# A MoE trunk whose last scatter lands on banks that already hold x + gate*sum

**Trace summary.** One profiled execution on the slowest core, in us unless ns is written; L12 is line 12 of the kernel. 1 busy time (PEld: TensorE's weight loads), 2 busy tenths in 40 slices (PEclk: granted clock), 3 DMA queues, 4 the chain that ended last, 5 costly groups with the idle time before them and its releaser, 6 DMA issues.

```text
span 1258.1 us, 15998 instructions
## 1 busy us (share of the span) xinstructions
PE 1143.1 (91%) x6140; PEld 610.9 (49%) x6140; DVE 351.1 (28%) x1120; ACT 306.2 (24%) x547; POOL 9.9 (1%) x44
## 2 busy tenths in 40 slices
PE   5999999997898978999978999997988988999976
PEld 1866448453443543554435747444434434555432
DVE  0495345221211211222114326222111111222123
ACT  1115323221221221222213213222112222222222
POOL 2000000000000000000000000000000000000000
PEclk9899999998998989999989999999888989999998
DMA  9999886999999999999999863999999999999993
GB/s 366 393 416 367 344 353 251 407 423 421 421 421 420 422 421 420 421 422 421 420 421 398 355 262 127 413 405 420 420 421 422 421 420 402 422 421 420 422 420 145
DMA packets 77531, 487.79 MB, mean 388 GB/s; under 512 B 7816, under 2 KB 8968, under 8 KB 23440
## 3 DMA queue, kind: packets, MB, share of 16 engines
q1 hardware_dynamic: 76288, 485.26, 94.0%
q10 hardware_dynamic: 1168, 1.52, 0.3%
HBM read 485.70 MB, written 1.05 MB: 387 GB/s over the span
## 4 chain that ended last, share of the span: by engine, by line
PE 65%; DMA 27%; SPq 3%; DVE 2%; issue 1%; ACT 1%; DVEq 0%; ACTq 0%
DMA ring<-in_moe_w 26%; PE PS L1428 23%; PE PS L1460 7%; PE PS L1370 7%; PE PS L1404 5%; PE PS L1391 4%; PE PS L1475 4%; PE PS L1331 3%; SPq L459 3%; DMA ring<-in_ada_w 2%; PE PS L1557 2%; PE PS L1505 2%; PE PS L1625 1%; PE PS L1368 1%; PE PS L1488 1%
## 5 line engine op out<-in xcount | busy, mean ns | idle before, releaser
L1428 PE MATMUL PS<-ring,xg 128*32 128x512 f32 (+2 forms) x928 | 183.9, 657 | 46.0 <-DMA ring<-in_moe_w 46.0
L1428 PE MATMUL PS<-ring,xn 128*64 128x512 f32 (+2 forms) x960 | 201.8, 610 | 17.5 <-DMA ring<-in_moe_w 17.5
L1460 PE MATMUL PS<-ring,hidT 128*32 128x512 f32 (+2 forms) x944 | 189.1, 596 | 1.4 <-DVE hidT L1117 1.4
L1428 PEld LDWEIGHTS PS<-ring,xg 128*32 128x32 f32 (+2 forms) x928 | 62.2, 138 | 165.5 <-issue 165.5
L1428 PEld LDWEIGHTS PS<-ring,xn 128*64 128x64 f32 (+2 forms) x960 | 68.6, 134 | 137.1 <-issue 137.1
L757 ACT ACTIVATE hid<-PS 128x256 f32<-128x256 f32 x54 | 20.8, 384 | 441.7 <-PE PS L1428 410.4
L1122 DVE SCALAR_TENSOR_TENSOR ypair<-PS,wslot,ypair 128x1024 fp32r<-128x1024 f32 x54 | 69.3, 1283 | 207.1 <-ACT ypair L767 207.1
L1114 DVE TENSOR_TENSOR hid<-PS,hid 128x256 f32<-128x256 f32 x54 | 22.9, 424 | 370.9 <-ACT hid L757 370.9
L1404 PE MATMUL PS<-hot,xh 128*128 128x256 f32 x416 | 114.9, 309 | 0.4 <-ACT xg L743 0.4
L1475 PE MATMUL PS<-ypair,hotT 128*128 128x512 f32 x416 | 106.1, 397 | 0.0
L1404 PE MATMUL PS<-hot,xl 128*128 128x256 f32 x416 | 103.2, 282 | 0.0
(11 more groups left out here) (253 smaller groups left out, 887.2 us busy)
## 6 DMA issues: line engine op xcount, KB each, us to landing
ring<-in_moe_w SPq DMA_DIRECT2D x378, 1024.0 KB, 19.8
ring<-in_ada_w SPq DMA_DIRECT2D x48, 1024.0 KB, 14.6
ring<-in_ev_w_in SPq DMA_DIRECT2D x10, 1024.0 KB, 15.8
ring<-in_ev_w_out SPq DMA_DIRECT2D x4, 1024.0 KB, 12.1
ring<-in_sh_w SPq DMA_DIRECT2D x4, 1024.0 KB, 16.4
ring<-in_od_w_in SPq DMA_DIRECT2D x4, 1024.0 KB, 13.9
ring<-in_od_w_out SPq DMA_DIRECT2D x4, 1024.0 KB, 14.2
xg<-in_moe_w SPq DMA_DIRECT2D x2, 1024.0 KB, 11.5
```

Source lines behind the costliest of these rows:

```text
L1428: ins = M(PS[o:o + rows, 6, :], tokens_in, w13[:, :, k, :], start=(k == 0), stop=(k == KD - 1))
L1460: ins = M(PS[o:o + rows, 4 + h, :], hidT[:, m, o:o + rows], (first_tiles[2].rearrange("p (k n) -> p k n", k=2) if slots[2][0] is None else ...
```

**Starting point.**

- time before, median of 3 runs: 1260.23 us (1259.28 to 1262.11)
- the profiled execution's own time: 1260.37 us
- its span: 1258.1 us
- PE (TensorE matmul) busy: 1143.1 us, 91%
- DVE (VectorE) busy: 351.1 us, 28%
- ACT (ScalarE) busy: 306.2 us, 24%
- HBM read: 485.70 MB, 387 GB/s over the span
- chain of waits: PE / DMA: 65% / 27%

**Reference program.**

```python
for l in range(DEPTH):
    mod = cond @ ada_w[l] + ada_b[l]
    sh1, sc1, g1, sh2, sc2, g2 = split(mod, 6)
    h = modulate(rmsnorm(x, norm1_g[l]), sh1, sc1)
    x = x + g1 * mixer(h)                     # attention + conv in layer 0, pooling in layer 1
    h = modulate(rmsnorm(x, norm2_g[l]), sh2, sc2)
    x = x + g2 * moe_ffn(h, ...)              # routed experts: w * ((silu(h w1) * (h w3)) w2), summed, + shared
return rmsnorm(x, final_g)
```

**Modification.**

- Ahead of the run, TensorE scatters the last group's y, and VectorE replaces the sums in banks 0 to 3 by x + gate * sum (`fold_x`).
- In the run y is weighed and gated in one VectorE step for each half of its columns, kept in f32, and scattered by f32 matmuls in the same trip, upper columns first (`gate_y`, `run_scatter`). The two steps of ScalarE and VectorE that split y, the scatter between the trip's up and down matmuls, the scatter after the loop and the residual step after it are gone.
- The first gather for the run goes behind the last group; the second uses bank 5 and no longer waits until the first has been taken. The turn of the one-hots goes ahead of the up matmuls.
- The run's down tiles come as two half tiles (one row of 1024 per partition), all first halves ahead of all second halves; down matmuls go by row half.
- Sums of squares after the run are taken by half (after layer 1 straight from PSUM); layer 0 copies its banks to x (`keep_x`); the final scaling reads PSUM.
- One counting semaphore stands for each four that gave back ring tiles.

```diff
+            def load_part(l, s, i, e, part, landing):
+                sp.dma_start(ring[:, s, part * (UNIT // 2):(part + 1) * (UNIT // 2)],
+                             (w1, w3, w2)[i][l, bass.ds(e, 1)].rearrange("o (p h k) n -> p h (o k n)", p=P, h=2)[:, part]
+                             ).then_inc(landing, 16)
...
                     for j in range(RUN):
-                        sp.wait_ge(run_up_free[l][j], i + 1)
+                        sp.wait_ge(run_up_free[l], i * RUN + (j + 1))
                         for n in range(2):
                             load_expert(l, 3 * RUN_CELL[j] + n, n, who[j], run_up_landed[l])
-                    for j in range(RUN):
-                        sp.wait_ge(run_down_free[l][j], i + 1)
-                        load_expert(l, 3 * RUN_CELL[j] + 2, 2, who[j], run_down_landed[l])
+                    for part in range(2):
+                        for j in range(RUN):
+                            if part == 0:
+                                sp.wait_ge(run_down_free[l], i * RUN + (j + 1))
+                            load_part(l, 3 * RUN_CELL[j] + 2, 2, who[j], part, run_down_landed[l][part])
...
+            def square_sums_by_half(n, trips=None):
+                load_table(ACT.Sqrt)
+                for c in range(TC):
+                    if n == 2:
+                        act.wait_ge(x_upper_added, c + 1)
+                    else:
+                        act.wait_ge(piece_scattered[1][c], trips)
+                    own.step(nc.scalar.activation(xn[:, c, 512:D], x[:, c, 512:D] if n == 2 else PS[:, 2 * c + 1, :],
+                                                  ACT.Square, scale=float(D) ** -0.5, accum_out=upper_sum[:, c:c + 1]))
...
+                for c in range(TC):
+                    if n == 2:
+                        act.wait_ge(x_added, TC * (n - 1) + c + 1)
+                    else:
+                        act.wait_ge(piece_scattered[1][TC + c], trips)
+                    own.step(nc.scalar.activation(xn[:, c, 0:512], x[:, c, 0:512] if n == 2 else PS[:, 2 * c, :],
+                                                  ACT.Square, scale=float(D) ** -0.5, accum_out=stat[:, c:c + 1]))
+                    own.wait()
+                    nc.scalar.activation(stat[:, 2 + c:3 + c], stat[:, c:c + 1], ACT.Sqrt, bias=upper_sum[:, c:c + 1]
+                                         ).then_inc(rms_ready, 1)
...
+            def fold_x(l):
+                dve.wait_ge(gate_ready, 3 * l + 3)
+                dve.wait_ge(groups_scattered, l + 1)
+                for n in range(2 * TC):
+                    own.step(V.tensor_tensor(residue(n), PS[:, n, :], gates[:, 1, n % 2 * 512:(n % 2 + 1) * 512], ALU.mult))
+                for n in range(2 * TC):
+                    own.wait(own.n - (2 * TC - 1) if n == 0 else None)
+                    own.step(V.tensor_tensor(PS[:, n, :], residue(n), x[:, n // 2, n % 2 * 512:(n % 2 + 1) * 512], ALU.add))
+
+            def keep_x(l, trips):
+                for n, (h, c) in enumerate((h, c) for h in (1, 0) for c in range(TC)):
+                    cols = slice(h * 512, (h + 1) * 512)
+                    dve.wait_ge(piece_scattered[l][n], trips)
+                    V.tensor_copy(x[:, c, cols], PS[:, 2 * c + h, :]).then_inc(x_upper_added if h else x_added, 1)
...
+            def gate_y(f, i):
+                for h in (1, 0):
+                    cols = slice(h * 512, (h + 1) * 512)
+                    dve.wait_ge(run_upper_filled[f.layer] if h else f.down_filled, i + (1 if h else NG + 1))
+                    V.scalar_tensor_tensor(out=y[:, cols], in0=PS[:, 4 + h, :], scalar=wslot[:, 0:1],
+                                           in1=gates[:, 1, cols], op0=ALU.mult, op1=ALU.mult
+                                           ).then_inc(run_upper_gated[f.layer] if h else f.y_split, 1)
...
+                fold_x(l)
                 trips = dve.value_load(ctl[0:1, 0:1], min_val=1, max_val=TRIPS - 2)
                 with dve.Fori(0, trips) as i:
                     entries = run_entries(i + 1)
+                    slot_weights(f, i + NG, RUN)
                     hidden(f, i + NG)
-                    slot_weights(f, i + NG, RUN)
                     dve.wait_ge(f.turn_filled, i + (NG + 1))
                     one_hot_run(f, entries)
-                    y_low(f, i + NG)
-                dve.wait_ge(f.gather_taken, trips * 2 + (2 * NG + 1))
-                residual(l, 1, lambda c: dve.wait_ge(half_scattered, l + 1) if c == 0
-                         else dve.wait_ge(f.scattered, trips + NG))
+                    gate_y(f, i)
+                if l == 0:
+                    keep_x(l, trips)
...
+            def run_scatter(f, i):
+                l = f.layer
+                for h in (1, 0):
+                    if h:
+                        pe.wait_ge(run_upper_gated[l], i + 1)
+                    else:
+                        pe.wait_ge(f.y_split, i + (NG + 1))
+                    for c in range(TC):
+                        M(PS[:, 2 * c + h, :], hotT[:, c, 0:P].bitcast(F32), y[:, h * 512:(h + 1) * 512], start=False,
+                          stop=False, skip_group_check=True).then_inc(piece_scattered[l][2 * (1 - h) + c], 1)
...
                 for g in range(NG):
                     group(g)
+                pe.wait_ge(f.hot_ready, NG + 3)
+                run_gather(f, 0)
+                scatter(f, NG).then_inc(groups_scattered, 1)
                 trips = pe.value_load(ctl[0:1, 0:1], min_val=1, max_val=TRIPS - 2)
                 with pe.Fori(0, trips) as i:
-                    pe.wait_ge(f.gather_taken, i * 2 + (2 * NG + 1))
                     run_gather(f, 1)
+                    turn(f, 0, MTW)
                     run_up(f, i)
-                    scatter(f, i + NG, run_up_free[l])
-                    turn(f, 0, MTW)
                     turn_hidden(f, i + (NG + 1))
                     run_down(f, i)
+                    run_scatter(f, i)
                     pe.wait_ge(f.hot_ready, i + (NG + 4))
-                    run_gather(f, 0, run_down_free[l])
-                pe.wait_ge(f.y_high, trips + NG)
-                for part in (yh, yl):
...
-                ins.then_inc(f.scattered, 1)
-                pe.wait_ge(f.gather_taken, trips * 2 + (2 * NG + 1))
```

More of the change, by code:

```diff
@@ L114, in trunk @@
         stat = sb("stat", [P, 4])
+        upper_sum = sb("upper_sum", [P, TC])
         unused = sb("unused", [P, 1])
@@ L171, in trunk @@
         first_third = sb("first_third", [P, UNIT], where=over)
+        over.close()
+        over = ExitStack()
+        y = sb("y", [P, D], where=over)
         over.close()
@@ L294, in trunk @@
         stored = sem("stored")
-        half_scattered = sem("half_scattered")
+        piece_scattered = [[sem(f"piece{l}_{n}_scattered") for n in range(2 * TC)] for l in range(2)]
+        x_upper_added = sem("x_upper_added")
+        groups_scattered = sem("groups_scattered")
+        run_upper_filled = [sem(f"run{l}_upper_filled") for l in range(2)]
+        run_upper_gated = [sem(f"run{l}_upper_gated") for l in range(2)]
         class Flow:
@@ L315, in __init__ @@
                 self.slotw_ready = sem(f"{tag}_slotw_ready")
-                self.scattered = sem(f"{tag}_scattered")
         main = [Flow(f"main{l}", l) for l in range(2)]
-        run_up_free = [[sem(f"run{l}_up_free{j}") for j in range(RUN)] for l in range(2)]
-        run_down_free = [[sem(f"run{l}_down_free{j}") for j in range(RUN)] for l in range(2)]
+        run_up_free = [sem(f"run{l}_up_free") for l in range(2)]
+        run_down_free = [sem(f"run{l}_down_free") for l in range(2)]
         run_up_landed = [sem(f"run{l}_up_landed") for l in range(2)]
-        run_down_landed = [sem(f"run{l}_down_landed") for l in range(2)]
+        run_down_landed = [[sem(f"run{l}_down{part}_landed") for part in range(2)] for l in range(2)]
         EXPERTS = [(g, j) for g in range(NG) for j in range(len(COLUMNS[g]))]
@@ L436, in piece_bank, with residue @@
             return PS[:, BANKS[i] if i < NEVEN else (5, 6, 0, 1)[(i - NEVEN) % 4], 0:512 if 16 <= i < NEVEN else T]
+        def residue(n):
+            return xg1[:].rearrange("p k s -> p (k s)")[:, n * 512:(n + 1) * 512]
         block = ctx.enter_context(nc.Block())
@@ L613, in _ @@
                            allow_small_or_imprecise_dtypes=True).then_inc(place_ready, 1)
-            pool.wait_ge(x_added, 2 * TC)
+            pool.wait_ge(xT_filled, 2 * KD + 1)
             nc.gpsimd.memset(up[:, :, 0:PADP], 0.0)
@@ L656, in square_sums @@
                         between()
+            def square_sums_by_half(n, trips=None):
[8 more added lines that the diff above has]
+                    own.wait()
+                    own.step(nc.scalar.activation(upper_sum[:, c:c + 1], upper_sum[:, c:c + 1], ACT.Identity,
+                                                  bias=eps[:, 0:1]))
+                for c in range(TC):
[5 more added lines that the diff above has]
```

(63 more changed lines are left out.)

**Effect.** The kernel now needs 0.71% less time.

The changed kernel takes 1250.57 us (median of 4 runs, 1249.02 to 1253.52); the kernel before, run beside it, takes 1260.95 us (1259.28 to 1262.11). The ratio on record is 0.9929, 95% interval 0.9915 to 0.9943: 0.7% faster, about 9 us. The two medians lie 10.4 us apart. The two profiled spans differ by 9.5 us, 1258.1 and 1248.6, and it is these two traces that can be laid side by side.

A forecast was written before the change was run, and what follows sets the result against it. It took the stretch behind the last up tile's landing as what can move, with TensorE the limit behind layer 0's down. Layer 1's 5.5 us and layer 0's 2.5 gave 8 us less, 1252.2 us; range 1248.5 to 1256.5.

The forecast's parts named there:

- Where it acts: Both layers' runs: only the stretch after the last up tile lands can move; the wait on the weight stream stays unchanged.
- Layer 0's gain: Layer 0: 2.5 us saved in all, carried to the end because the next layer's stream waits for its routing.
- The scatter ahead of the landing: End of up to end of down, each layer: 2.07 us scatter moves into TensorE's idle time; 6.79 becomes 5.5, 1.3 us saved.
- The down tiles do not limit: Layer 1's run: the stream was busy for only 0.70 of 1228 to 1238, so down tiles do not limit.
- Layer 1's tail: End of down to last scaling in layer 1: 10.9 us falls to 6.7, 4.2 us saved.
- The four f32 scatters: Behind the down matmuls: 3.5 us, estimated from L1370's 0.22 us for each instruction of 256 columns.
- the 3.2 us behind them: Layer 1, behind the scatters: squares, root, reciprocal and scaling of the last pieces, about 3.2 us.
- Layer 0's tail: End of down to layer 1's projection: TensorE itself limits; 12.9 us falls to 11.7, 1.2 us saved.
- the 3.4 us for the transposes: Behind layer 0's down: TensorE's transposes take 3.4 of the 11.7 us.
- the other three terms: Behind layer 0's down on TensorE: scatter 3.5, leftover gather 2.0, modulation columns 2.8 us.
- The slower side: Waits keep TensorE's clock low through down, scatter and layer 1's projection: about 1264 us; slower by over 0.2%, chance 0.05.
- The four forecast stretches: Up's end to down's end, 1.3 us saved per layer; behind down, 4.2 in layer 1 and 1.2 in layer 0.

**Why the prediction was right, and which term was mis-sized.**

The main cause of the gain: the step x + gate * sum, four VectorE passes of 1.23 us each, stood behind the last scatter in both layers, with the norm behind it; now it runs while TensorE waits for the last up tile, in layer 1 from 1216.88 to 1222.17 with the up matmuls at 1223.32. By the runs this fold is worth 2.6 us in layer 1 and 1.4 us in layer 0, 4.1 us in all of the 8.8 that the stretches from the end of up on give. The scatter moved ahead of the last up tile's landing gives 2.2 us. The rest is 0.5 us in each layer from the shorter chain of y (weighing, splitting and scattering it), 0.8 in layer 1 from the squares by half and out of PSUM, and 0.7 in layer 0 from TensorE's clock. With the fold undone (banks with the bare sum, the step back behind the scatter, and the squares over whole rows with it) the kernel took 1256.55 us, and layer 1's stretch from the end of down to the last scaling was 10.36 us where the changed kernel has 6.93 and the kernel before 10.88.

- **Where it acts.** I said that only what lies behind the landing of the last up tile of each layer's run can move, and that the weight stream would not. The stretches from the end of up on, two in each layer, hold 8.8 of the 9.5 us between the profiled spans. With the order of work alone changed, tiles were given back sooner and the last up tile landed at 1228.13 us, where it was 1227.83. Layer 0's gain does carry to the end: from layer 1's projection to its up matmuls pass 544.8 us, where it was 545.2.
- **The scatter ahead of the landing, 1.3 us a layer.** Measured 1.1 in both, as the work on the hidden rows that is then exposed took 2.0 us and not 1.9. It is so alone as well: with the order of work around the run alone changed, up's end to down's end fell from 6.8 to 5.66 us.
- **The down tiles do not limit.** Right: with the down tiles whole the kernel took 1251.09 us and the stretch was 5.65 us, as with halves.
- **Layer 1's tail, from the end of down to the last scaling, 10.9 to 6.7 us.** Measured 6.93. The four f32 scatters took 3.70 us where I had put 3.5; the 3.2 us behind them were right. By the runs the 3.95 us saved are made up of 2.6 from the fold (10.36 to 7.73), 0.8 from the squares by half, with squares and scaling out of PSUM (7.73 to 6.93), and 0.5 from the shorter chain of y (10.88 to 10.36).
- **Layer 0's tail, from the end of down to layer 1's projection, 12.9 to 11.7 us.** This is the mis-sized term: it came to 10.3. That TensorE itself becomes the limit was right: without the leftover gather of 1.74 us the projection began 1.4 us sooner. Wrong were the 3.4 us for the transposes. They took 2.05 us for all sixteen; the other three terms (3.5, 2.0 and 2.8) came to 3.70, 1.74 and 2.71. I had taken the size from their row in the chain of before, 3.60 us, which is a time at a granted clock of 0.57. The row of the transposes before, and the windows before (679.00 to 682.50) and after (676.40 to 678.50) over them (us; PE, PEld, DVE, ACT, POOL busy; PEclk, DMA share, GB/s):

```profile
679.13 3.60 PE L1317 MATMUL PS<-ident,xn 128*128 128x128 f32 x16 [2.75 <-DVE xn L855]
```

```profile
679.00:682.50 3.50, 3.37 (x16) 3.13 (x17) 1.07 (x4) 1.64 (x6) 0.12 (x1) 0.57 1.08 375
```

```profile
676.40:678.50 2.10, 2.00 (x19) 1.81 (x16) 0.21 (x1) 0.67 (x2) 0.30 (x2) 1.00 1.03 376
```

Before, TensorE sat idle for 2.75 us ahead of the transposes, waiting for VectorE, and then ran them at nearly the lower of its levels, 1.2 GHz. Now the scatter, the gather and the modulation columns run up to them without a gap, and the clock is at 2.4 GHz, 1.00 in the window. The Trainium skill, TensorE: Matmul & The Clock Gate, section "What's actually happening", says that the throttled clock is the default and that activity releases it; the trace agrees, with 0.57 behind the idle stretch and 1.00 behind unbroken work. The fall does not come at once. With the order of work alone changed TensorE idled equally long, ran the first eight transposes at the full clock (1.00), and only the other eight, behind one more gap, at the lower level (0.50):

```profile
678.33 1.16 PE L1316 MATMUL PS<-ident,xn 128*128 128x128 f32 x8 [2.75 <-DVE xn L854]
679.96 1.97 PE L1316 MATMUL PS<-ident,xn 128*128 128x128 f32 x8 [0.48 <-DVE xn L854]
```

With the fold undone the gaps were 0.63 and 0.47 us, the window over the transposes had a clock of 1.00, and the scaled rows of the second chunk (128 tokens) were followed by the projection after 1.34 us (678.12 to 679.46) where it took 2.03 us before (680.70 to 682.73). So in that run 0.7 us of layer 0's gain is clock. That it came back because the gap closed is read from these rows; no run changes the gap alone.

- **The slower side.** I feared that gaps between dependent steps would leave the clock low through down, scatter and projection. The gap between up and down is 2.0 us and held one short pair of transposes; down took 3.64 us before and after, at a clock of 1.00, and the scatter behind it 3.70 us in both layers, also at 1.00, so it cost nothing.

The four forecast stretches came to 8.8 us where I had 8: layer 0's tail gave 1.4 us more, and the other three together 0.6 less, so part of the error cancelled. The profiled spans differ by 9.5 us; the remaining 0.7 (0.4 between layer 1's projection and its run, 0.3 and -0.2 in the up matmuls, 0.1 at the start and 0.1 at the end) are within what the seven traces show for stretches that nothing changed. The forecast sum has no term for them, and that they came out as a gain is luck.

What stays open is how the 0.5 us that the chain of y gives splits between one VectorE step in place of two, the in-trip scatter and the wait for the leftover gather's readers. No run separates them, nor the halves of the squares from the copy to x that went with them.

**What to carry to other kernels.**

When an engine waits for the last tile of a stream, look for steps behind the last use of that tile that do not depend on it: a sum that is linear in the last contribution can have its gate and its base folded in before that contribution comes. It may even cost more work in all, as here, where VectorE was busy 355.6 us in the changed kernel and 351.6 with the fold undone. And take the price of TensorE work from rows at the clock that it will have after the change: a row measured behind a gap is too dear if the change closes the gap.

**What the runs showed of the hardware.**

The up matmuls of the run, the same instructions in each kernel, took between 8.57 and 10.10 us in the traces, always behind a wait for the stream. The seven traces differ there by up to 1.5 us, more than most single pieces of this change are worth. That is why the pieces were read from the tails behind them. The clock accounts for the spread: in all fourteen cases the time multiplied by the granted clock is 7.0 to 7.1 us. The windows of a fast case and of a slow one (us; PE, PEld, DVE, ACT, POOL busy; PEclk, DMA share, GB/s):

```profile
653.51:662.08 8.57, 8.52 (x64) 2.13 (x64) 0.00 (x0) 0.00 (x0) 0.00 (x0) 0.83 1.03 411
```

```profile
656.09:666.18 10.09, 10.04 (x64) 2.39 (x64) 0.60 (x4) 0.00 (x0) 0.00 (x0) 0.70 1.01 419
```

The halves of the squares have a price too: on ScalarE a square with its sum took 1.06 us over 1024 columns and 0.61 us over 512 columns, and each was followed by a read of the sum of 0.19 us.
